# The last modulation piece moved between the two halves of the prompt's last projection, and one expert chunk moved ahead in the load queue

## The chip, the cores and the metric

The kernel runs on one core of one Trainium2 chip. The metric is the time of one execution on the device in microseconds. A run of the kernel before took 1682.85 us (median of 3 runs, 1682.35 to 1683.47).

## The reference

One layer of a hybrid backbone is computed in float32 for 128 prompt tokens and 256 sample tokens of width 1024:

```python
mod = silu(cond) @ w_ada + b_ada                  # six vectors of 1024 per condition
sh1, sc1, g1, sh2, sc2, g2 = split(mod, 6)
h = rmsnorm(x, g_pre_mix) * (1 + sc1) + sh1
y = (g_attn * (o_attn @ w_o_attn) + g_ssd * (o_ssd @ w_o_ssd)) @ w_out
x = x + g1 * rmsnorm(y, g_post_mix)
h = rmsnorm(x, g_pre_ffn) * (1 + sc2) + sh2
aff = softmax(h @ w_router)                       # 16 experts
gates, idx = top_k(aff.T, cap)                    # per expert 16 prompt and 32 sample tokens
ye = (silu(h[idx] @ w_gate) * (h[idx] @ w_up)) @ w_down * gates
x = x + g2 * rmsnorm(scatter_add(ye), g_post_ffn)
```

The attention and state-space branches that give `o_attn` and `o_ssd` come first and are not touched. The weights of the 16 experts, 24 MB for each, are read once.

## The kernel before

The program is written out by hand, one instruction stream per engine, with counting semaphores between them. TensorE (PE) does the products, VectorE (DVE) and ScalarE (ACT) take results out of PSUM, and the sync engine (SP) issues nearly all loads from one list: each load stands behind a wait until its buffer has been used, and a wait that isn't met holds all loads behind it. Mixer weights come in chunks of 1024 x 512 (2 MB) in a few slots, expert weights in chunks of the same size into the same memory.

Around the change the order on PE is: the output projection of the sample tokens (L807), then `mixer_out(0, 0)`, the first 512 output columns of the prompt's projection, with the transposes of the new sample x in between (`turn`); `router(1)` and `router(2)`, products with 16 columns for the two sample tiles; `mixer_out(0, 1)`, the other 512 columns, with the transposes of the sample affinities (`sample_affinity`) after its first two steps over k; `ada(11)`, the last of the twelve pieces of the modulation, a product of the conditions with a 2 MB chunk that gives only two rows and is therefore packed four to the array; then an index product, the transposes and the router of the prompt (`x_to_cm(0, ...)`, `router(0)`), `ada_cm(11)`, which turns the row of `ada(11)`, and the gathers of the tokens of the first four experts (`sample_part` and what follows). Then `first_expert` begins, its chunks 0 to 7 being gate and up by turns and chunks 8 to 11 down. Each float32 matmul of the code appears as two products in the trace, so `mixer_out` is sixteen products, four of them ahead of `sample_affinity`, and `ada(11)` is sixteen.

DVE does the routing of the samples meanwhile: it copies the turned affinities (L2497), finds the 32 best tokens of each expert in four rounds (`best`, L2441 to L2444), and spreads the indices (`columns`, L2449). Only then, in its program order, it goes on with the prompt: `y_mean(0)`, `gated(0, 1)`, `x_new(0)` (L2409).

ACT squares the two halves of the prompt's projection (`y_square`), which also frees their banks, and copies the row of `ada(11)` to SBUF (`late_row`). The four banks of this stage are taken in turn, and ACT's order of releases is the order in which PE filled them.

The buffer of the chunk `ada(11)` (`early_7`, named slot "c") is used again for chunk 7 of the first expert. SP's list in this stretch (L1364 to L1379): the chunk of `ada(11)`, a part of chunk 8, chunk 3 once the first output chunk is used, chunk 2 once the second one is used, the small part of chunk 0, the larger part of chunk 0 once the prompt's new x is written, then chunk 7, parts of 9 and 8, and the rest of 9 after the prompt's router. From chunk 10 on (L1380, `chunk_used_up`) each load waits for a chunk of the first expert to be used, and from the second expert on (L1398) 4 MB pairs wait for the units of the expert before.

Of the kernel before, what the change touches and what calls it, by code (L numbers as in the profile page):

```python
# [20 lines left out]
ACT = mybir.ActivationFunctionType  # L21
# [161 lines left out]
def build(nc, t_in, t_out, consts, scratch):  # L183
    ctx = ExitStack()
    with ctx:
# [4 lines left out]
        def sem(name):  # L190
            if name not in sems:
                sems[name] = ctx.enter_context(nc.semaphore(name))
            return sems[name]

        def at(kib, *shape):

            n = int(np.prod(shape))
            off = int(kib * 256)
            assert off + n <= 53184, (kib, shape)
            v = arena[:, off:off + n]  # L200
            if len(shape) == 1:
                return v
            names = "abcd"[:len(shape)]
            return v.rearrange(f"p ({' '.join(names)}) -> p {' '.join(names)}",
                               **{k: s for k, s in zip(names[1:], shape[1:])})
# [101 lines left out]
        early_7, early_8a, early_8b = at(178, KT, CW), at(194, 6, CW), at(130, 2, CW)  # L307
# [17 lines left out]
        late_row = at(160, CW)  # L325
# [54 lines left out]
        n_dispatch = len(beside_experts)  # L380
        beside_experts.update({(NE - 3 + n // 2, 1 + 3 * (n % 2)): ("gate", n) for n in range(4)})
        piece_no = {p: n for n, (_, p) in enumerate(sorted(beside_experts.items()))}

        def y_sq(t, half):
            n = {0: 44, 1: 28, 2: 30}[t] + half
            return stat[:, n:n + 1]
# [33 lines left out]
        def _(pe):  # L420
# [12 lines left out]
            def p_bank(k=1):  # L433

                n = n_p[0]
                n_p[0] += k
                if n + k > 4:
                    pe.wait_ge(sem("p_free"), n + k - 4)
                return psum[:, n % 4] if k == 1 else None

            def p_done(mm):
                mm.then_inc(sem("p_ready"), 1)

            def x_bank():

                n = n_x[0]
                n_x[0] += 1
                first, size, since = x_ring
                if n - since >= size:
                    pe.wait_ge(sem("x_free"), n - size + 1)  # L450
                return psum[:, first + (n - since) % size]
# [9 lines left out]
            def chunk(*key):  # L461

                n = chunk_no[key]
                slot = chunk_slot[n]
                pe.wait_ge(sem(f"w_in_slot{slot}"), 16 * (slot_load[n] + 1))
                return weight_slot[slot]

            def chunk_used(key, signal="p_ready", value=None):

                AT["chunk_end"][chunk_no[key]] = (signal, n_p[0] if value is None else value)  # L470
# [23 lines left out]
            def ada(n, b):  # L494


                w = chunk("ada", n)
                for k in range(KT):
                    q = k % 4
                    mm = pe.matmul(b[32 * q:32 * q + 32, :], cond[:, k, :], w[:, k, :], start=k < 4, stop=k >= 4,  # L500
                                   tile_position=(0, 32 * q))
                return mm
# [35 lines left out]
            b = x_bank()  # L538
# [6 lines left out]
            b = x_bank()  # L545
# [68 lines left out]
            b = x_bank()  # L614
# [4 lines left out]
            b = x_bank()  # L619
            mm = pe.matmul(b[:, 0:NT * 64], ones, tmp_a[:, :, :], start=True, stop=True)  # L620
            x_done(mm)
            for d, tri in ((0, tri_f), (1, tri_b)):
                b = x_bank()
# [38 lines left out]
            for u, (g, t) in enumerate(units):  # L662
# [9 lines left out]
                if t == 0:  # L672
                    for d in range(2):
                        pe.wait_ge(sem("xdec_ready"), 4 * g + d + 1)
                        pe.wait_ge(sem("x_free"), btm_at)
                        b = x_bank()
# [3 lines left out]
                if t == 1:  # L680
                    for d in range(2):
                        pe.wait_ge(sem("xdec_ready"), 4 * g + 2 + d + 1)
                        b = x_bank()
# [10 lines left out]
                b = x_bank()  # L694
# [6 lines left out]
                if t:  # L701
# [4 lines left out]
                    for d in range(2):  # L706
                        fresh = (t == 1) == (d == 0)
                        b = x_bank()
# [152 lines left out]
            for i in range(NA + 2):  # L861
# [20 lines left out]
                if 1 <= i <= NA:  # L882
                    h, t = pairs[i - 1]
                    pe.wait_ge(sem("x_free"), aT_at[i - 1])
                    b = x_bank()
# [37 lines left out]
            b = x_bank()  # L923
# [11 lines left out]
            def router(t):  # L935
                b = x_bank()
                for k in range(KT):
                    if k % 4 == 0:
                        pe.wait_ge(sem("x_free"), x2_at[t, k // 4])
                    mm = pe.matmul(b[:, 0:NE], x2T[:, k, t * P:(t + 1) * P], wr_scaled[:, min(t, 1), k, :],  # L940
                                   start=k == 0, stop=k == KT - 1)
                x_done(mm)
# [3 lines left out]
            def mixer_out(t, j, between={}):  # L946
                w_o = chunk("out", j)
                b = p_bank()
                for k in range(KT):
                    if k in between:  # L950
                        between[k]()
                    mm = pe.matmul(b[:, :], mergedT[:, k, t * P:(t + 1) * P], w_o[:, k, :],
                                   start=k == 0, stop=k == KT - 1)
                p_done(mm)
                AT["w_out"].append(n_p[0])
                if t == TILES[-1]:
                    chunk_used(("out", j))
# [31 lines left out]
            mixer_out(0, 0, {3: lambda: turn(1), 6: lambda: turn(2)})  # L989
            router(1)  # L990
            router(2)
            mixer_out(0, 1, {2: sample_affinity})
            p_done(ada(11, p_bank()))
            chunk_used(("ada", 11))
            ada_at.append(("p_free", n_p[0]))
            pe.wait_ge(sem("idx_ready"), 1)
            b = x_bank()
            x_done(pe.matmul(b[:, 0:GE * CAP_S], ones[0:NE, :], idx0_s[0:NE, :], start=True, stop=True))
# [15 lines left out]
            b = p_bank()  # L1014
# [4 lines left out]
            b = x_bank()  # L1019
            x_done(pe.matmul(b[:, 0:GE * CAP_P], ones[0:NE, :], idx0_p[0:NE, :], start=True, stop=True))  # L1020
            pe.wait_ge(sem("S0_ready"), 3)
            for half in range(2):
                b = p_bank() if half else x_bank()
# [269 lines left out]
        def _(sp):  # L1293
            sp.dma_start(x_cm.rearrange("p k n -> p (k n)"), t_in["x_cm"]).then_inc(sem("x_in"), 16)
            sp.dma_start(vecs, t_in["vectors"]).then_inc(sem("vec_in"), 16)
            def used(*key):
                name, value = AT["chunk_end"][chunk_no[key]]
                sp.wait_ge(sem(name), value)
# [28 lines left out]
            def load(n, s):  # L1327
                sp.dma_start(slots[s].rearrange("p k n -> p (k n)"), expert_w[n // EC, n % EC // 2, :, n % 2])\
                  .then_inc(sem(f"ff_slot{s}"), 16)

            def load_early(c, dst, k0, n=None):
                n_ = dst.shape[1]
                n = c if n is None else n
                sp.dma_start(dst.rearrange("p k n -> p (k n)"), expert_w[n // EC, n % EC // 2, :, n % 2, k0 * CW:(k0 + n_) * CW])\
                  .then_inc(sem(f"ff_early{c}"), 16)
# [29 lines left out]
            load_early(8, early_8a, 0)  # L1365
            used("out", 0)
            load(3, 2)
            used("out", 1)
            load(2, 1)
            load_early(0, early_0b, 6)  # L1370
            sp.wait_ge(sem("xnew_ready"), 6)
            load_early(0, early_0a, 0)
            used("ada", 11)
            load_early(7, early_7, 0)
            load_early(9, early_9a, 0)
            load_early(8, early_8b, 6)
            sp.wait_ge(sem("x_free"), AT["routed"])
# [149 lines left out]
        def _(act):  # L1527
# [3 lines left out]
            def p_take():  # L1531
                n = n_p[0]
                n_p[0] += 1
                act.wait_ge(sem("p_ready"), n + 1)
                return psum[:, n % 4]

            def p_free(ins):
                return ins.then_inc(sem("p_free"), 1)
# [81 lines left out]
            for q in range(2):  # L1620
                rows = slice(64 * q, 64 * q + 64)
                b = p_take()
# [54 lines left out]
            for dst in (v1, proj4, v5):  # L1677
                if dst is v5:
                    act.wait_ge(sem("ssd_over"), 1)
                for ct in range(4):  # L1680
                    b = p_take()
# [30 lines left out]
            for j in range(2):  # L1712
                b = p_take()
# [24 lines left out]
            for i in range(KT):  # L1738
                b = p_take()
# [10 lines left out]
            def y_square(t, j):  # L1750

                act.wait_ge(sem("p_free"), n_p[0])
                b = p_take()
                p_free(act.activation(ysq_out[:, j, :], b[:, :], ACT.Square, scale=D ** -0.5, accum_out=y_sq(t, j)))

            def x_square(t):

                m = TILES.index(t)
                act.wait_ge(sem("xnew_ready"), 2 * m + 2)
                if m:  # L1760
                    act.wait_ge(sem("xsq_ready"), m)
                act.activation(sq_out, x[:, t, :], ACT.Square, scale=D ** -0.5, accum_out=stat[:, 32 + t:33 + t])\
                   .then_inc(sem("xsq_ready"), 1)

            def l_exp(t):

                act.wait_ge(sem("lgm_ready"), TILES.index(t) + 1)
                act.activation(lg[:, t, :], lg[:, t, :], ACT.Exp, accum_out=l_sum[:, t:t + 1]).then_inc(sem("lge_ready"), 1)
# [9 lines left out]
            l_exp(1)  # L1778
            l_exp(2)
            y_square(0, 0)  # L1780
            y_square(0, 1)

            b = p_take()
            p_free(act.activation(late_row, b[:, :], ACT.Copy))
            x_square(0)

            def to_experts(half, cnd, o, cap):
# [923 lines left out]
```

## Time and profile before

| | |
|---|---|
| median of the runs shown | 1682.85 us (1682.35 to 1683.47) |
| the profiled execution | 1680.52 us |
| its span, first to last instruction | 1678.7 us |
| mean granted TensorE clock | 0.974 of full speed |
| busy: PE, DVE, ACT, POOL | 1516.8, 550.0, 333.6, 100.2 us |
| bytes moved | 512.44 MB, mean 305 GB/s |

The profile is of one execution, with times in microseconds from its first instruction. A row's engine is PE, PEld (weight load of PE), DVE, ACT, POOL or SP; L952 is line 952 of the kernel. The granted clock is 1.00 at 2.4 GHz and 0.50 at 1.2 GHz.

### The profile page before, as it was taken

How to read it: one execution, taken by the hardware profiler on the slowest of the kernel's cores; microseconds unless marked ns; L12 is line 12 of the kernel's file. 1: busy time of each engine (PE TensorE's matmuls, PEld its weight loads, DVE VectorE, ACT ScalarE, POOL GpSimd, SP SyncE). 2: the span in 40 equal slices, each digit the busy share in tenths (PEclk: the TensorE clock that was granted, in tenths of full speed). 3: DMA queues.
4: the chain of work that ended last, by engine and by line, in shares of the span. 5: the costliest groups of instructions: out<-in, count | busy, mean ns of one | idle time of the engine just before them, and what ended most of it. 6: DMA issues, size and time to landing. Idle time of an engine off the chain costs nothing.

```text
span 1678.7 us, 16208 instructions
## 1 busy us (share of the span) xinstructions
PE 1516.8 (90%) x6552; PEld 730.6 (44%) x6552; DVE 550.0 (33%) x1194; ACT 333.6 (20%) x873; POOL 100.2 (6%) x123
## 2 busy tenths in 40 slices
PE   7999999999999999999999887878887888988787
PEld 4555555579655555556433332222222222322233
DVE  3447888676445555571111110000100000101002
ACT  1446556420034332021100000000000000010101
POOL 0003222230000002000000000000000000000000
PEclk9999999999999999999999999989999998999999
DMA  8244433433224426649999999999999999999996
GB/s 364 101 165 151 150 126 126 156 132 151 75 113 185 167 101 252 250 186 402 420 425 430 435 426 436 427 433 431 431 431 431 432 431 431 430 431 430 433 427 255
DMA packets 30185, 512.44 MB, mean 305 GB/s; under 512 B 3568, under 2 KB 3952, under 8 KB 10016
## 3 DMA queue, kind: packets, MB, share of 16 engines
q1 hardware_dynamic: 24048, 490.67, 69.8%
q0 software_dynamic: 5920, 20.61, 3.7%
q8 instruction: 52, 0.85, 0.2%
q14 instruction: 21, 0.17, 0.0%
q10 hardware_dynamic: 144, 0.13, 0.0%
HBM read 506.59 MB, written 4.82 MB: 305 GB/s over the span
## 4 chain that ended last, share of the span: by engine, by line
PE 53%; DMA 31%; DVE 10%; ACT 3%; issue 2%; DVEq 0%; POOL 0%; SPq 0%; ACTq 0%; POOLq 0%
DMA arena<-in_expert_chunks 31%; PE psum L1173 15%; PE psum L787 7%; PE psum L477 5%; PE psum L722 3%; PE psum L807 3%; PE psum L1140 3%; PE psum L853 2%; PE psum L1193 2%; PE psum L488 2%; ACT arena L1658 1%; DVE arena L2086 1%; PE psum L566 1%; PE psum L500 1%; PE psum L529 1%
## 5 line engine op out<-in xcount | busy, mean ns | idle before, releaser
L1173 PE MATMUL psum<-arena 128*64 128x512 f32 x1856 | 436.4, 625 | 77.8 <-DMA arena<-in_expert_chunks 77.8
L1173 PEld LDWEIGHTS psum<-arena 128*64 128x64 f32 x1856 | 139.8, 144 | 360.2 <-issue 295.1
L1193 PE MATMUL psum<-arena 128*64 128x512 f32 x896 | 207.8, 618 | 47.2 <-DMA arena<-in_expert_chunks 46.4
L2615 DVE TENSOR_TENSOR arena<-arena,psum 128x512 f32<-128x512 f32 x30 | 20.6, 688 | 424.2 <-PE psum L1173 402.3
L477 PE MATMUL psum<-arena 128*128 128x384 f32 x448 | 148.4, 487 | 0.0
L1193 PEld LDWEIGHTS psum<-arena 128*64 128x64 f32 x896 | 65.7, 142 | 181.5 <-issue 120.2
L787 PE MATMUL psum<-arena 128*128 128x384 f32 x384 | 127.9, 486 | 0.0
L1815 ACT ACTIVATE arena<-psum 32x512 f32<-32x512 f32 (+1 forms) x70 | 38.2, 546 | 421.7 <-PE psum L1193 390.1
L477 PEld LDWEIGHTS psum<-arena 128*128 128x128 f32 x448 | 84.0, 190 | 57.7 <-issue 3.9
L2621 DVE COPY arena<-psum 128x512 f32<-128x512 f32 x30 | 20.8, 692 | 248.9 <-PE psum L1183 248.9
L488 PE MATMUL psum<-arena 128*128 128x512 f32 x224 | 98.1, 592 | 0.0
L1429 POOL TENSOR_TENSOR arena<-arena 128x1 f32<-128x1 f32 x45 | 24.9, 554 | 1208.0 <-DVE arena L2669 841.2
L1835 ACT ACTIVATE arena<-psum 128x512 f32<-128x512 f32 x30 | 17.9, 597 | 393.2 <-PE psum L1173 367.7
L787 PEld LDWEIGHTS psum<-arena 128*128 128x128 f32 x384 | 71.7, 191 | 46.0 <-issue 1.5
L722 PE MATMUL psum<-arena 128*128 128x192 f32 x448 | 73.4, 326 | 1.0 <-DVE arena L2173 1.0
L722 PEld LDWEIGHTS psum<-arena 128*128 128x128 f32 x448 | 72.8, 190 | 1.7 <-issue 1.7
L488 PEld LDWEIGHTS psum<-arena 128*128 128x128 f32 x224 | 42.1, 190 | 50.7 <-issue 50.7
L1646 ACT ACTIVATE arena<-arena 128x128 f32<-128x128 f32 x192 | 57.2, 386 | 0.0
L807 PE MATMUL psum<-arena 128*128 128x512 f32 x112 | 48.8, 593 | 0.0
L1140 PE MATMUL psum<-arena 128*64 128x256 f32 x384 | 44.2, 390 | 0.9 <-DVE arena L2597 0.5
L853 PE MATMUL psum<-arena 128*128 128x384 f32 x128 | 42.0, 487 | 0.4 <-DVE arena L2311 0.4
L529 PE MATMUL psum<-arena 128*128 128x128 f32 (+1 forms) x218 | 38.4, 282 | 2.7 <-DVE arena L2141 1.1
(331 smaller groups left out, 1413.1 us busy)
## 6 DMA issues: line engine op xcount, KB each, us to landing
arena<-in_expert_chunks SPq DMA_DIRECT2D x81, 4096.0 KB, 21.9
arena<-in_mixer_chunks SPq DMA_DIRECT2D x39, 2048.0 KB, 8.4
arena<-in_expert_chunks SPq DMA_DIRECT2D x24, 2048.0 KB, 12.6
arena<-cs_rows POOLq DMA_DIRECT2D x24, 512.0 KB, 4.8
arena<-in_expert_chunks SPq DMA_DIRECT2D x8, 1024.0 KB, 17.7
arena<-in_expert_chunks SPq DMA_DIRECT2D x2, 1536.0 KB, 13.5
arena<-in_mixer_chunks SPq DMA_DIRECT2D x2, 1024.0 KB, 23.3
arena<-in_h_cm POOLq DMA_DIRECT2D x8, 256.0 KB, 3.1
```

What stands on the lines that cost most here:

```text
L477: mm = pe.matmul(b[:, 0:NTOK], w[:, k, ct * P:(ct + 1) * P], h1T[:, k, :], start=k == 0, stop=k == KT - 1)
L488: mm = pe.matmul(b[:, :], h1T[:, k, t * P:(t + 1) * P], w[:, k, :], start=k == 0, stop=k == KT - 1)
L529: mm = pe.transpose(b[0:width, at_:at_ + rows], src, ident[0:rows, 0:rows])
L722: mm = pe.matmul(psum[:, bank, 0:HT], w[:, k, ct * P:(ct + 1) * P], b[:, k, :], start=k == 0, stop=k == KT - 1)
L787: mm = pe.matmul(b[:, 0:NTOK], w[:, k, n % 4 * P:(n % 4 + 1) * P], h1T[:, k, :], start=k == 0, stop=k == KT - 1)
L807: mm = pe.matmul(b[:, :], a[:, k, :], w[:, k, :], start=k == 0, stop=k == 3)
L853: mm = pe.matmul(psum[:, o_bank[ct], 0:NTOK], w[:, k, ct % 4 * P:(ct % 4 + 1) * P], oTa[:, k, :], start=k == 0, stop=k == KT - 1)
L1140: mm = pe.matmul(psum[HALF * q:HALF * (q + 1), bank, 0:2 * P], src[:, k0 + k, :], w_k[:, 2 * P * q:2 * P * (q + 1)], start=bool(opens and ...
L1173: mm = pe.matmul(psum[HALF * q:HALF * (q + 1), hidden_banks(e, u)[up], :], x_in[:, k, :], w_k, start=k == 0, stop=k == KT - 1, tile_positi ...
L1193: mm = pe.matmul(psum[HALF * q:HALF * (q + 1), 5 + e % 2, :], hT[:, KT * u + k, :], w[q][:, k, :], start=bool(not u and k == 0), stop=bool ...
L1646: last = act.activation(e_, e_, ACT.Identity, scale=-1.0, bias=cs[:, t, 32 * d + 8 * g + h:32 * d + 8 * g + h + 1])
L1815: cp = act.activation(dst[CAP_S * i:CAP_S * (i + 1), c0 + q * width:c0 + (q + 1) * width], psum[HALF * q + lo:HALF * q + lo + CAP_S, bank, ...
```

## The change

In PE's stream `ada(11)` stands before `mixer_out(0, 1)` instead of after it. In ACT's stream the copy of its row stands before the square of the second half instead of after it, as the banks are now filled in that order. In SP's list chunk 7 of the first expert, with its wait for `ada(11)`, stands right behind chunk 3, ahead of the wait for the second output chunk. No instruction is added or removed.

```diff
--- before.py
+++ after.py
@@ -989,10 +989,10 @@
             mixer_out(0, 0, {3: lambda: turn(1), 6: lambda: turn(2)})
             router(1)
             router(2)
-            mixer_out(0, 1, {2: sample_affinity})
             p_done(ada(11, p_bank()))
             chunk_used(("ada", 11))
             ada_at.append(("p_free", n_p[0]))
+            mixer_out(0, 1, {2: sample_affinity})
             pe.wait_ge(sem("idx_ready"), 1)
             b = x_bank()
             x_done(pe.matmul(b[:, 0:GE * CAP_S], ones[0:NE, :], idx0_s[0:NE, :], start=True, stop=True))
@@ -1365,13 +1365,13 @@
             load_early(8, early_8a, 0)
             used("out", 0)
             load(3, 2)
+            used("ada", 11)
+            load_early(7, early_7, 0)
             used("out", 1)
             load(2, 1)
             load_early(0, early_0b, 6)
             sp.wait_ge(sem("xnew_ready"), 6)
             load_early(0, early_0a, 0)
-            used("ada", 11)
-            load_early(7, early_7, 0)
             load_early(9, early_9a, 0)
             load_early(8, early_8b, 6)
             sp.wait_ge(sem("x_free"), AT["routed"])
@@ -1778,10 +1778,10 @@
             l_exp(1)
             l_exp(2)
             y_square(0, 0)
-            y_square(0, 1)
-
             b = p_take()
             p_free(act.activation(late_row, b[:, :], ACT.Copy))
+            y_square(0, 1)
+
             x_square(0)
 
             def to_experts(half, cnd, o, cap):
```

## Rows read from the trace of the kernel before

**Rows 1.** Page, part 4: the chain that ended last, by engine

```profile
PE 53%; DMA 31%; DVE 10%; ACT 3%; issue 2%; DVEq 0%; POOL 0%; SPq 0%; ACTq 0%; POOLq 0%
```

**Rows 2.** Busy time by stretch: stretch, length, engines, clock, DMA share, GB/s

```profile
738.50:744.50 6.00, 6.00 (x19) 2.45 (x21) 5.11 (x19) 0.28 (x1) 0.00 (x0) 1.00 0.00 0
...
744.00:767.00 23.00, 20.30 (x158) 15.07 (x159) 11.56 (x45) 8.34 (x20) 1.63 (x3) 0.93 0.94 388
767.00:769.00 2.00, 2.00 (x22) 1.45 (x20) 0.42 (x1) 0.38 (x1) 0.31 (x1) 1.00 0.42 98
...
838.00:842.00 4.00, 4.00 (x16) 1.49 (x18) 1.36 (x2) 0.00 (x0) 0.00 (x0) 1.00 0.80 287
...
769.00:1660.00 891.00, 762.70 (x3468) 271.47 (x3464) 76.68 (x126) 59.69 (x113) 0.20 (x1) 0.96 1.00 429
```

**Rows 3.** SP's waits, 640 to 860: us in total, times, longest

```profile
SPq L1328 <- PE psum L1140: 39.3, 8, 16.1
```

**Rows 4.** Timeline of SP: start, duration, what it issued

```profile
744.16 0.33 SPq L1328 DMA_DIRECT2D arena<-in_expert_chunks  x1
...
767.82 0.33 SPq L1328 DMA_DIRECT2D arena<-in_expert_chunks  x1
...
838.01 0.33 SPq L1398 DMA_DIRECT2D arena<-in_expert_chunks  x1
```

**Rows 5.** Timeline of PE: start, duration, products, idle before

```profile
731.61 3.68 PE L940 MATMUL psum<-arena 128*128 128x16 f32 x32
735.13 3.62 PE L952 MATMUL psum<-arena 128*128 128x512 f32 x4
...
738.81 5.32 PE L952 MATMUL psum<-arena 128*128 128x512 f32 x12
744.06 1.92 PE L500 MATMUL psum<-arena 128*32 128x512 f32 x16
...
746.99 1.32 PE L529 MATMUL psum<-arena 128*128 128x128 f32 x8 [0.59 <-DVE arena L2409]
749.11 1.93 PE L940 MATMUL psum<-arena 128*128 128x16 f32 x16 [0.80 <-DVE arena L2420]
...
759.02 15.67 PE L1140 MATMUL psum<-arena 128*64 128x256 f32 x128 [0.42 <-DVE arena L2537]
...
774.99 7.13 PE L1140 MATMUL psum<-arena 128*64 128x256 f32 x64
```

**Rows 6.** Chain that ended last, in order of time: start, duration, what

```profile
739.01 0.42 DVE arena L2497
...
745.35 0.13 DVE arena L2399
...
746.18 1.42 DVE arena L2409 x2
...
753.13 2.68 PE psum L985 x24
```

**Rows 7.** Timeline of DVE and ACT, 736 to 745

```profile
736.68 0.24 DVE L2435 TENSOR_SCALAR arena<-arena 128x16 f32<-128x16 f32 x1
...
739.01 0.41 DVE L2497 COPY arena<-psum 16x256 f32<-16x256 f32 x1 [1.26 <-PE psum L529]
...
744.22 0.60 ACT L1754 ACTIVATE arena<-psum 128x512 f32<-128x512 f32 x1 [7.20 <-PE psum L952]
```

**Rows 8.** Granted clock (third number from the end), by half microseconds

```profile
734.50:735.00 0.50, 0.50 (x7) 0.50 (x6) 0.00 (x0) 0.13 (x2) 0.47 (x1) 1.00 1.07 459
...
735.50:736.00 0.50, 0.50 (x1) 0.11 (x1) 0.43 (x3) 0.00 (x0) 0.00 (x0) 0.50 0.69 295
...
738.50:739.00 0.50, 0.50 (x4) 0.39 (x3) 0.00 (x0) 0.00 (x0) 0.00 (x0) 1.00 0.01 0
...
759.00:759.50 0.50, 0.47 (x3) 0.34 (x5) 0.50 (x1) 0.50 (x3) 0.00 (x0) 0.50 0.76 328
...
762.50:763.00 0.50, 0.50 (x8) 0.38 (x6) 0.00 (x0) 0.00 (x0) 0.00 (x0) 1.00 1.01 426
```

## The prediction

> **What bounds the kernel now.** I read the views in the order of the groups. The chain of waits gives TensorE (PE) 53% of the span and the expert weights' transfers 31% [rows 1]. So the kernel has two regimes, and the busy times by stretch place the border: from 769 us to 1660 us the transfer engines are busy throughout at 429 GB/s, while before that they stand idle from 738.5 to 744.5 (share 0.00), thin out from 767 to 769 (0.42) and dip from 838 to 842 (0.80) [rows 2]. After 842 the end is set by bytes. Before it, what counts is what ends those holes. SP's longest wait on the first expert is 16.1 us, for PE [rows 3]: `load(10)` goes out at 767.82, when expert 0 has used chunk 1, and the first pair load at 838.01, when expert 1 has used its last gate/up unit [rows 4]. Both wait for PE's progress, none for earlier bytes. From 759.02 on no idle time ahead of an expert product in PE's rows is put down to a transfer; the first one waits for DVE [rows 5]. So a shift of PE's first expert goes through to the end, microsecond for microsecond, and a byte that lands earlier than needed buys nothing.
>
> Back from 759.02 the chain runs over DVE: copying the sample affinities (739.01), the four rounds of top-k up to 745.35, the prompt's residual `x_new(0)` (746.18), then PE's gathers [rows 6]. DVE had been idle 1.26 us before that copy, waiting for PE's affinity transposes, although the affinities were written at 736.92 [rows 7]. The transposes stand behind the first four products of `mixer_out(0, 1)`, which took 3.62 us because the granted clock was 0.50 then [rows 5, 8]. That is where this change puts sixteen more products.
>
> **PE's move.** `ada(11)` leaves its place after `mixer_out(0, 1)` (744.06, sixteen products, 1.92 us) for the place before it [rows 5]. What it leaves is no path: PE is next released there by DVE's `x_new(0)` after 0.59 us of idle [rows 5], and the index product that stood behind `ada(11)` is read by DVE only after `x_new(0)`. Removed: 0. What it enters is the path. The products of `ada(11)` fall on the half clock (1.2 GHz) that begins with the routers' end at 735 and is back at 2.4 GHz by 738.5 to 739 [rows 8]. At full clock sixteen of them take 1.92 us and four wide products 1.77 (twelve took 5.32) [rows 5], so I size them as four wide products at half clock too: 3.6 us, the very stretch that the four of `mixer_out` fill now. These four then run at full clock, and the transposes come 1.77 us later. I take +1.8 us. From both sides: if `ada(11)` doesn't stretch at half clock, it is done at 737.0, some of the four run in the rest of the slow stretch, and the cost is about +1.0; if it doesn't bring the clock back, the four still take 3.6 us, and the cost is +3.6. Below nothing is excluded: work is only put ahead of the transposes.
>
> The Trainium skill (TensorE: Matmul & The Clock Gate, "Measured speedup vs the span model") gives less for packing narrow products than the four used here: 3.07 times for four row tiles, 2.38 for three column tiles. By 3.07 `ada(11)` would take 4.5 us at half clock and the sum would be about +2.7. The trace disagrees: sixteen in 1.92 us against 0.44 for one wide product is nearly four at a time, and the measurement decides.
>
> **What follows on PE, ACT and DVE.** The rest of `mixer_out(0, 1)` ends at 745.9 instead of 744.1. ACT's square of that tile takes 0.6 us (744.22 before) [rows 7]: done near 746.6. DVE's top-k, itself 1.8 later, ends at 747.15, so it still is the later of the two, with some 0.5 us to spare; without that cover the cost would be what the square ends later. ACT's copy of the modulation row moves from the prompt's second square's back to its front, near 738.7, where ACT is idle until 744 [rows 7]; what is queued behind it, the square, has no input before 745.9. Cost 0. PE's wait for a bank asks only that the result four banks back has been read, which is the case before 735. Cost 0. `ada_cm(11)`, the transposes of the row, keeps its place. Then `x_new(0)`, the prompt's transposes, router, top-k and gathers follow as before: shift +1.8 at 759.02, hence 760.8.
>
> **SP's move.** One instruction moves, the 2.10 MB load of chunk 7 into the buffer of `ada(11)`; it passes the wait for the second output chunk, `load(2, 1)`, both parts of chunk 0 and the wait for the new x. Its own wait ends near 738.7, in the idle stretch of the transfer engines [rows 2], so it keeps nothing behind it: `load(2, 1)` waits for `mixer_out(0, 1)` in any case and goes out at 745.9 instead of 744.16 [rows 4]. Chunk 7 fills 4.9 of the six idle microseconds (2.10 MB at 429 GB/s). Gain, 0: PE needs chunk 7 at about 786 (chunks 4 and 5 run for 7.13 us from 774.99 [rows 5], then 6, then 7), and `load(10)` behind the whole group waits for PE. What becomes late: chunk 2 and chunk 0, 4.19 MB from 745.9 at the 388 GB/s of 744 to 767 [rows 2], are in at 756.7, four microseconds before the first expert at 760.8. The queue then runs dry at about 763.5 instead of 767 and starts again at 769.6: the hole of 767 to 769 grows to some six microseconds. The hole is moved, not closed.
>
> **The first expert's clock.** PE's first 128 expert products took 15.67 us, twice 64 took 14.26 [rows 5]: the clock was 0.50 from 759.0, after narrow gathers and waits, to about 762.4 [rows 8]. With everything 1.8 us later, this slow stretch may fall elsewhere. Bounds: -1.4 us if it goes, 0 if it stays; a second one further forward is a rival below. I take 0, as the work just ahead of it is the same.
>
> **Sum.** +1.8 - 0 + 0 + 0 = +1.8 us. The profiled execution took 1680.52 us (span 1678.7, and 1.8 around it), so it would be 1682.3; the median of the runs is 2.3 above it, so I forecast 1684.6 us, between 1683.6 and 1686.2 by the bounds of the first term with the clock unchanged.
>
> **Rivals.**
> *The clock gives it back.* The same delay, but the first expert starts at full clock: +1.8 - 1.4 = +0.4, 1683.2 us. For it: the slow stretch started 0.05 us before the expert's first product [rows 5, 8], so a small shift decides. Against: the narrow gathers ahead of it are unchanged.
> *The clock takes more.* `ada(11)` doesn't lift the clock (+3.6, 1686.5), or its old place, now some 3 us with only two index products between the end of `mixer_out(0, 1)` and `x_new(0)`, lets it fall again. Then the prompt's router (1.93 us) doubles: +3.7, 1686.6; and if that lasts over the gathers' 24 products (2.68 us on the chain [rows 6]), +6.4, 1689.2. For it: both falls in these rows came after narrow products and short waits [rows 5, 8]. Against: the emptied stretch is shorter than that of the two routers' 16-column products (3.68 us) before the fall at 735 [rows 5]. The Trainium skill (TensorE: Matmul & The Clock Gate, "Why this matters for your kernels") warns that idle gaps between bursts of matmuls drop the clock, and by it this rival would be likelier. The rows neither bear that out nor deny it: the gaps in this stretch are 0.8 us at most.
> *The other side: bytes were the bound.* If the first expert, or `load(10)`, were held by bytes still queued, chunk 7's 4.9 us in the idle stretch would bring the whole stream forward: 1682.85 - 4.9 = 1678.0 us. It decides as soon as PE waits for a transfer between 759 and 838. Against it: the 16.1 us of SP's wait and the thin 767 to 769. That chunk 7 doesn't get into the idle stretch I exclude: its wait ends 5 us before the next load's.
> *No shift at all*, if DVE had other reason to be late at 739: 1682.9.
>
> **How the numbers follow.** Forecast 0.50, clock gives back 0.18, takes more 0.20, bytes 0.08, no shift 0.04. A measurement here tells about 0.2% from no change, 3.4 us: within it are the forecast, the give-back, no shift and the smallest quarter of "takes more", 0.77 in all; slower 0.15; faster 0.08. The range 1682.0 to 1687.2 holds all but the bytes and the larger half of "takes more".
>
> **What would show it.** Right: the affinity copy on DVE at about 740.8 with a longer wait for PE ahead of it; chunk 7 issued near 738.7 and transfers in the stretch idle before; `load(10)` about 1.8 us later with a longer hole before it; everything after 842 shifted alike. Wrong: `load(10)` earlier than 767.8, a PE wait on a transfer in the first expert, or an affinity copy that hasn't moved.

## The result and the profile after

The changed kernel took 1684.66 us (median of 21 runs, 1683.12 to 1688.93), the kernel before, beside it, 1682.45 us (21 runs, 1679.73 to 1685.05). The ratio is 1.0015 with a 95% interval of 1.0009 to 1.0021, that is +2.5 us (1.5 to 3.5): slower by a little, and within the 0.2% that the text above calls no change. The forecast was +1.8 us and 1684.6.

The profiled execution took 1684.79 us, its span is 1683.0 us. PE's timeline in it (start, duration, products, idle before), to be laid beside [rows 5]:

```profile
732.27 3.75 PE L940 MATMUL psum<-arena 128*128 128x16 f32 x32
735.96 3.44 PE L500 MATMUL psum<-arena 128*32 128x512 f32 x16
739.33 1.98 PE L952 MATMUL psum<-arena 128*128 128x512 f32 x4
...
741.37 5.32 PE L952 MATMUL psum<-arena 128*128 128x512 f32 x12
...
749.55 1.97 PE L529 MATMUL psum<-arena 128*128 128x128 f32 x8 [1.10 <-DVE arena L2409]
751.67 3.57 PE L940 MATMUL psum<-arena 128*128 128x16 f32 x16 [0.16 <-DVE arena L2420]
...
757.88 3.64 PE L985 MATMUL psum<-arena 128*128 128x128 f32 x24
...
764.74 14.03 PE L1140 MATMUL psum<-arena 128*64 128x256 f32 x128 [0.42 <-DVE arena L2537]
```

The sixteen products of `ada(11)` (L500) take the half-clock stretch, 3.44 us against a forecast of 3.6, and the four wide ones run after them in 1.98. From the routers' start to the prompt's transposes (L529) it is 17.28 us; before it was 15.38 [rows 5], so +1.9. Then comes what the sum did not have: the prompt's router takes 3.57 us (1.93 before), and from the transposes to the first expert it is 15.19 us (12.03 before): +3.2. The first 128 expert products take 14.03 us (15.67 before): -1.6. The remaining 0.66 us lies ahead of the change: the routers start at 732.27 and not at 731.61.

DVE's copy of the turned affinities, and ACT's two movers, from their timelines:

```profile
741.57 0.41 DVE L2497 COPY arena<-psum 16x256 f32<-16x256 f32 x1 [3.08 <-PE psum L529]
...
739.48 0.60 ACT L1782 ACTIVATE arena<-psum 128x512 f32<-128x512 f32 x1 [1.72 <-PE psum L500]
746.78 0.60 ACT L1754 ACTIVATE arena<-psum 128x512 f32<-128x512 f32 x1 [6.71 <-PE psum L952]
```

The wait for PE ahead of that copy grew from 1.26 us [rows 7] to 3.08. ACT copies the modulation row in the middle of a pause, and squares the second half behind it.

What SP issued (chunk 7, chunk 2, chunk 10, first pair), then the busy time by stretch (last two numbers: DMA share and GB/s):

```profile
739.47 0.33 SPq L1334 DMA_DIRECT2D arena<-in_expert_chunks  x1
746.71 0.33 SPq L1328 DMA_DIRECT2D arena<-in_expert_chunks  x1
771.90 0.33 SPq L1328 DMA_DIRECT2D arena<-in_expert_chunks  x1
842.08 0.33 SPq L1398 DMA_DIRECT2D arena<-in_expert_chunks  x1
```

```profile
738.50:744.50 6.00, 6.00 (x22) 2.42 (x15) 2.73 (x10) 0.60 (x1) 0.00 (x0) 0.95 0.73 268
...
764.50:772.50 8.00, 7.76 (x72) 6.25 (x74) 1.29 (x8) 2.82 (x6) 0.31 (x1) 1.00 0.02 8
...
769.00:1660.00 891.00, 759.05 (x3473) 271.85 (x3469) 76.52 (x127) 60.00 (x114) 0.52 (x2) 0.96 1.00 428
```

Chunk 7 goes out 7.2 us ahead of chunk 2, and the stretch that was idle carries 268 GB/s. The hole before `load(10)` has become eight microseconds with a share of 0.02 (two with 0.42 before [rows 2]). `load(10)` itself is 4.08 us later than the 767.82 of [rows 4], the first pair load 4.07, the span 4.3. From 769 on they carry 428 GB/s, as before (429). The hole was moved.

The granted clock (third number from the end) shows where the extra time on PE is:

```profile
748.50:749.00 0.50, 0.00 (x0) 0.00 (x0) 0.40 (x2) 0.00 (x0) 0.17 (x1) 1.00 0.53 164
...
749.50:750.00 0.50, 0.45 (x2) 0.46 (x3) 0.50 (x1) 0.00 (x0) 0.00 (x0) 0.50 1.14 492
...
759.00:759.50 0.50, 0.50 (x4) 0.50 (x4) 0.45 (x3) 0.00 (x0) 0.00 (x0) 0.50 1.10 467
...
760.00:760.50 0.50, 0.50 (x7) 0.50 (x6) 0.43 (x3) 0.50 (x3) 0.00 (x0) 1.00 1.08 459
```

From about 749.3 to 759.5, over the prompt's transposes, router and gathers, PE ran at 1.2 GHz. In the profile of before that stretch was at full clock, and the first expert's start was at half [rows 8]:

```profile
749.50:750.00 0.50, 0.50 (x7) 0.50 (x6) 0.12 (x2) 0.00 (x0) 0.30 (x1) 1.00 1.18 492
753.50:754.00 0.50, 0.50 (x7) 0.50 (x6) 0.47 (x3) 0.00 (x0) 0.00 (x0) 1.00 1.10 451
```

### The profile page after: what moved, and what is told of

Its sections match the earlier page's. It is cut to its first block, busy times and chain, and to the rows that moved or that the text cites. A ratio compares the mean times of both kernels' runs of the same rounds, so it can differ in the third digit from the quotient of the medians.

```text
span 1683.0 us, 16208 instructions
## 1 busy us (share of the span) xinstructions
PE 1516.3 (90%) x6552; PEld 734.2 (44%) x6552; DVE 550.1 (33%) x1194; ACT 333.4 (20%) x873; POOL 100.1 (6%) x123
## 4 chain that ended last, share of the span: by engine, by line
PE 52%; DMA 33%; DVE 10%; ACT 3%; issue 2%; SPq 0%; DVEq 0%; POOL 0%; ACTq 0%
DMA arena<-in_expert_chunks 32%; PE psum L1173 15%; PE psum L787 7%; PE psum L477 5%; PE psum L722 3%; PE psum L807 3%; PE psum L1140 3%; PE psum L853 2%; PE psum L1193 2%; PE psum L488 2%; DMA arena<-in_mixer_chunks 2%; ACT arena L1658 1%; DVE arena L2086 1%; PE psum L500 1%; PE psum L529 1%
## 5 line engine op out<-in xcount | busy, mean ns | idle before, releaser
L1429 POOL TENSOR_TENSOR arena<-arena 128x1 f32<-128x1 f32 x45 | 24.8, 552 | 1210.3 <-DVE arena L2669 841.4
L529 PE MATMUL psum<-arena 128*128 128x128 f32 (+1 forms) x218 | 39.1, 287 | 2.8 <-DVE arena L2141 1.2
## 6 DMA issues: line engine op xcount, KB each, us to landing
arena<-in_expert_chunks SPq DMA_DIRECT2D x81, 4096.0 KB, 21.9
```

The source lines that it names most:

```text
L529: mm = pe.transpose(b[0:width, at_:at_ + rows], src, ident[0:rows, 0:rows])
```

## The experiments

Two theories were tried. *Path*: the end is set by PE's way to the first expert, `ada(11)` lengthens it by standing ahead of the affinity transposes, and an early chunk 7 is worth nothing; its rival is that *bytes* bind. *Clock*: a large part of the cost is the emptied gap after `mixer_out(0, 1)`, in which the clock falls. Changes against the kernel before, in microseconds, are worked out from the ratios and their intervals.

| run | ratio (95%) | us |
|---|---|---|
| the change | 1.0015 (1.0009 to 1.0021) | +2.5 |
| e1, PE and ACT part alone | 1.0010 (1.0002 to 1.0019) | +1.7 |
| e2, SP part alone | 1.0042 (1.0029 to 1.0055) | +7.1 |
| e3, the change, affinities first | 1.0014 (1.0005 to 1.0022) | +2.4 |
| e4, the change, gap filled | 1.0013 (1.0004 to 1.0021) | +2.2 |
| e5, before, one copy of `ada(11)` ahead | 1.0009 (1.0000 to 1.0018) | +1.5 |
| e6, before, gap emptied | 0.9996 (0.9987 to 1.0005) | -0.7 |
| e7, before, four copies ahead | 1.0045 (1.0031 to 1.0058) | +7.6 |
| e8, before, affinities one step earlier | 1.0002 (0.9993 to 1.0011) | +0.3 |

**e1, the part on PE and ACT alone.** SP's list is that of the kernel before (the diffs of e1, e3 and e4 are against the changed kernel, the others against the kernel before):

```diff
+            used("out", 1)
+            load(2, 1)
+            load_early(0, early_0b, 6)
+            sp.wait_ge(sem("xnew_ready"), 6)
+            load_early(0, early_0a, 0)
             used("ada", 11)
             load_early(7, early_7, 0)
-            used("out", 1)
-            ...
```

> PE's and ACT's part of the change alone; chunk 7 is loaded where the kernel before loads it. Path theory: the products of ada(11) ahead of the affinity transposes are the whole cost, so this is slower than before by the same 1.8 us (1 to 3.6), load(10) goes out some 2 to 4 us later than at 767.8, and the hole in the transfers before it is shorter than with the whole change. Bytes theory: with chunk 7 back behind chunk 0, the transfers end later, so this is 3 us or more slower than the whole change.

It cost +1.7 us (0.3 to 3.2), not to be told from the whole change. Its profile has `load(10)` at 770.69, and the stretches of the transfers (share and GB/s last) are those of before, idle first and then busy nearly up to it:

```profile
738.50:744.50 6.00, 6.00 (x17) 2.62 (x16) 4.16 (x15) 0.35 (x1) 0.00 (x0) 1.00 0.11 46
763.00:770.50 7.50, 7.08 (x67) 5.66 (x68) 1.47 (x8) 2.57 (x5) 0.00 (x0) 1.00 0.71 294
```

So putting chunk 7 back cost nothing that can be measured. The bytes theory wanted 3 us more than the whole change, which is outside the interval: the early bytes were worth nothing, as the path theory has it.

**e2, SP's part alone.** `ada(11)` stays behind `mixer_out(0, 1)`, chunk 7 and its wait go ahead of chunk 2:

```diff
+            used("ada", 11)
+            load_early(7, early_7, 0)
             used("out", 1)
             load(2, 1)
             ...
-            used("ada", 11)
-            load_early(7, early_7, 0)
```

> SP's part of the change alone: ada(11) stays after mixer_out(0, 1), and chunk 7 with its wait is put ahead of chunk 2 and chunk 0. Its wait then ends only at 746, so chunk 7, 2 and 0 (6.3 MB from 746, at 388 GB/s 16 us) bring chunk 0 in near 762, 3 us after the 759.0 at which the first expert could start. Path theory: PE waits for a transfer there for the first time, and the kernel is about 3 us slower than before; this shows what bytes cost once the margin is gone. If transfers were the bound everywhere, the order alone would change nothing: 0 us, and load(10) as before.

The direction was right, the size not: +7.1 us (4.9 to 9.3). SP sits on its wait until 750.08, then chunk 0 is the last of four loads, and for the first time an expert product waits for a transfer (PE's timeline):

```profile
762.98 2.00 PE L1026 MATMUL psum<-arena 128*128 128x64 f32 x16 [0.44 <-DVE arena L2526]
768.77 16.62 PE L1140 MATMUL psum<-arena 128*64 128x256 f32 x128 [3.79 <-DMA arena<-in_expert_chunks]
```

Beside these 3.79 us the clock fell again during the wait: PE was at half clock from 767.2 to 774.1, and the first 128 products took 16.62 us instead of 14.03. Bytes do bind once the margin (four microseconds in the change, by the prediction's estimate) is gone; and in this profile the wait cost more than its length.

**e3, the change with the affinity transposes directly behind `ada(11)`.**

```diff
-            mixer_out(0, 1, {2: sample_affinity})
+            mixer_out(0, 1, {0: sample_affinity})
```

> The whole change, but the affinity transposes stand right behind ada(11), ahead of all of mixer_out(0, 1). Path theory: DVE's copy of the affinities comes 1.8 us earlier than with the whole change, at the same distance from the routers' end as before (about 3.5 us), top-k ends that much earlier, and then the square of the prompt's second half, not top-k, is the later by about 1 us: the time falls to between before and before + 1 us, 1 to 2 us better than the whole change. If the transposes' place is not what costs, the time stays at that of the whole change (+2.2 us over before).

The time stayed at +2.4 us (0.8 to 3.7), above the 0 to 1 that the path theory expected of it, though the interval reaches into that, and as its rival had it. In the profile the transposes did come sooner, 5.5 us after the routers' start (8.9 with the change), but DVE then waits for ACT's square of the second half, which no longer ends before top-k:

```profile
738.55 0.38 PE L529 MATMUL psum<-arena 128*16 128x128 f32 x2
738.77 7.03 PE L952 MATMUL psum<-arena 128*128 128x512 f32 x16
...
746.62 0.21 DVE L2399 TENSOR_SCALAR arena<-arena 128x1 f32<-128x1 f32 x1 [1.25 <-ACT arena L1754]
```

Two ways meet at `x_new(0)`: affinities and top-k on DVE, and the end of `mixer_out(0, 1)` with its square. In the kernel before they are half a microsecond apart, and `ada(11)` ahead of `mixer_out(0, 1)` delays both. Relieving one brings up the other. The profile of e1 is the fair one to compare, since both had no half clock between 725 and 745 us and 10.2 us of it after: there the affinity transposes come 1.7 us later than in e3 (7.24 and 5.52 us after the routers' start), the prompt's transposes only 0.3 us (15.64 and 15.31). I had set what then remains at 1 us; in time it can't be told from the whole.

**e4, the change with the gap filled** by products into a bank that is overwritten later:

```diff
+            first_bank = p_bank()
+            for h in range(2):
+                pe.matmul(first_bank[:, h * 2 * P:(h + 1) * 2 * P], ident, cst[:, 0:2 * P], start=True, stop=True)
             pe.wait_ge(sem("idx_ready"), 1)
             ...
+            for h in range(2):
+                pe.matmul(first_bank[:, h * 2 * P:(h + 1) * 2 * P], ident, cst[:, 0:2 * P], start=True, stop=True)
             x_to_cm(0, 0)
```

> The whole change, with four extra float32 products of 128x256 (two before the index product, two after it, 0.85 us each pair at full clock) that write a bank which the gathers overwrite later; they fill the stretch that ada(11) left between mixer_out(0, 1) and x_new(0). Clock theory: the clock no longer falls to 0.50 at the prompt's transposes, so the prompt's router takes 1.9 us and not 3.6, and the first expert starts about 3 us earlier than in the profile of the changed kernel; the end gains less, 0 to 2 us, if the clock then falls at the first expert's start as before. Rival: the gap has nothing to do with the fall; the router still takes 3.6 us, and the extra products change the time by 0.

In the profile the clock theory holds: the router is back at 1.93 us and the first expert starts 13.07 us after the transposes instead of 15.19.

```profile
752.93 1.32 PE L529 MATMUL psum<-arena 128*128 128x128 f32 x8
755.06 1.93 PE L940 MATMUL psum<-arena 128*128 128x16 f32 x16 [0.80 <-DVE arena L2424]
...
766.00 14.03 PE L1144 MATMUL psum<-arena 128*64 128x256 f32 x128 [0.42 <-DVE arena L2541]
```

In time it is not shown: +2.2 us against +2.5 for the change, with intervals of a microsecond or more each way. In this execution the half clock after the routers lasted about twice as long (6.8 us) as in the first profiles of before and after (3.4), and ate the gain (the transposes come at 744.55, 10.5 us after the routers' start).

**e5, a copy of `ada(11)` ahead, the original left in the gap**, and **e7, four copies:**

```diff
+            pe.wait_ge(sem("p_free"), n_p[0] - 3)
+            for _ in range(1):                 # e7: range(4)
+                ada(11, psum[:, n_p[0] % 4])
             mixer_out(0, 1, {2: sample_affinity})
```

> The kernel before, with ada(11) done twice: a copy ahead of mixer_out(0, 1), whose result is overwritten, and the original in its old place. This is the delay of the affinity transposes without the emptied gap. If the delay of the transposes is the cost of the change (path theory, the term of +1.8), this is +1.8 us (1 to 3.6) like the change. If the emptied gap and the clock's fall in it are most of the cost (clock theory), the prompt's router stays at 1.9 us in the profile and the time is nearer to before than the change is, +0 to +1.

> The kernel before with four copies of ada(11) ahead of mixer_out(0, 1) and the original in its place: the delay of the transposes made four times as large. Path theory: four times 1.75 us at full clock, so DVE's copy of the affinities, load(10) and the end all come 7 us later (6 to 9 with a part of it at half clock). If the transfers, or another engine, covered delays of this size, the end would move by clearly less than load(10)'s delay, by 0 to 3 us.

One copy cost +1.5 us (0.0 to 3.0), four +7.6 (5.2 to 9.8): in keeping with the 1.8 and 7 of the path theory, and nothing absorbs a delay of the size of four. For one copy the interval begins at no change, and its profile does not show the delay by itself:

```profile
732.60 3.64 PE L940 MATMUL psum<-arena 128*128 128x16 f32 x32
736.17 1.92 PE L500 MATMUL psum<-arena 128*32 128x512 f32 x16
738.02 1.98 PE L952 MATMUL psum<-arena 128*128 128x512 f32 x4
...
748.24 1.32 PE L529 MATMUL psum<-arena 128*128 128x128 f32 x8 [0.59 <-DVE arena L2412]
```

In this execution the clock did not fall after the routers. The copy took 1.92 us and the four wide products 1.98 instead of the 3.62 of before [rows 5], so that the prompt's transposes come 15.64 us after the routers' start, only 0.3 us more than the 15.38 of before. With one copy the prompt's router took 2.37 us, part of it at half clock although the gap was full. In the profile with four copies the first pair load comes at 844.04, and the span is 1685.4, again 841.4 us more.

**e6, the gap emptied and nothing put ahead.**

```diff
-            p_done(ada(11, p_bank()))
+            w11 = chunk("ada", 11)
+            p_done(pe.matmul(p_bank()[:, 0:2 * P], ident, w11[:, 0, 0:2 * P], start=True, stop=True))
```

> The kernel before, with the sixteen products of ada(11) replaced in their old place by two products of 256 columns (0.4 us instead of 1.9; this leaves out the last modulation piece). Nothing stands ahead of the transposes, work is only taken out of the gap. Path theory: PE waited there for DVE anyway, so 0 us. Clock theory: the clock falls to 0.50 in the emptied gap, the prompt's router takes 3.6 us, the first expert starts about 3 us later, of which 1.4 to 1.6 come back in its first 128 products: +1.5 us, slower although work was removed.

It was -0.7 us (-2.2 to +0.8). The clock theory's +1.5 is outside the interval: an emptied gap by itself is no cost that can be measured. The router did take 3.12 us in the profile, but the kernel before has such executions too, as e9 and e11 show (3.56 and 2.42 us).

**e8, the affinities one step earlier.**

```diff
-            mixer_out(0, 1, {2: sample_affinity})
+            mixer_out(0, 1, {1: sample_affinity})
```

> The kernel before with the affinity transposes after the first step of mixer_out(0, 1) instead of the second: two products fewer ahead of them, all else as before. Path theory: DVE's copy of the affinities comes up to 1.7 us earlier (at half clock; 0.4 if the clock is up, since then the affinities themselves are waited for); but mixer_out(0, 1) still ends at 744.1 and the square behind it at 744.8, so x_new(0) gains 0.5 us at most and the time is within 0 to -0.6 us of before. If the transposes' place alone set the time, -1.7 us.

+0.3 us (-1.2 to +1.9): no gain, in keeping with the second way to `x_new(0)`. No run gave a version measurably faster than the kernel before.

**e9 to e12, two further profiles of each of the two kernels, unchanged.**

> The kernel before, unchanged, profiled again. Path theory: the end is where it is because of the first pair load, so the span is that load's issue plus 841 us here too (840.7 to 841.4), and the pair load comes 70.2 us after load(10), whatever the clock did. Clock as scatter (the falls lie elsewhere in each execution of the same program): the half-clock stretch at the first expert's start (128 products in 15.7 us) is not there again or lies over the router and the gathers, and load(10) is 1 to 3 us later than 767.8. If the falls belong to the program's order, they are where they were: 735 to 738.5 and 759 to 762.4 counted from the same products.

> The changed kernel, unchanged, profiled again. Path theory: span = first pair load + 841 us and 70.2 us from load(10) to that load. Clock as scatter: the distance from the routers' start to load(10), 39.6 us in the first profile, is 37 to 40 here. If the emptied gap makes the clock fall each time, the prompt's router takes 3.5 us again and the distance is 39.6 again.

> The kernel before, a third time. As for the second look: span = first pair load + 841 us; the distance from the routers' start to load(10), 36.2 us in the first profile, scatters by the clock between 35 and 38.

> The changed kernel, a third time. Span = first pair load + 841 us. Over the three looks at each kernel, the distance from the routers' start to load(10) is longer with the change by 1 to 3 us in the mean (forecast 1.8).

From each profile: routers' start (R), the prompt's transposes (X), `load(10)`, the first pair load, the span; and the time at half clock between 725 and 745 us and after 745 us (to 780), added up from the granted clock of quarter microseconds.

| profile | R | R to X | X to load(10) | R to load(10) | pair load | span less pair load | half clock to 745 | half clock after 745 |
|---|---|---|---|---|---|---|---|---|
| before | 731.61 | 15.38 | 20.83 | 36.21 | 838.01 | 840.7 | 3.4 | 3.4 |
| before, e9 | 732.52 | 15.38 | 21.77 | 37.15 | 839.86 | 840.8 | 3.4 | 6.8 |
| before, e11 | 732.40 | 16.73 | 21.85 | 38.58 | 841.17 | 841.1 | 6.8 | 6.8 |
| after | 732.27 | 17.28 | 22.35 | 39.63 | 842.08 | 840.9 | 3.4 | 10.2 |
| after, e10 | 731.91 | 17.29 | 22.51 | 39.80 | 841.89 | 840.8 | 3.4 | 10.2 |
| after, e12 | 733.85 | 18.89 | 22.86 | 41.75 | 845.78 | 841.3 | 6.8 | 10.2 |

From the timelines of PE and SP: the first expert and `load(10)` in the second profile of before, and the whole way in the third profile of after, where the end of the routers, all of `ada(11)` and a part of the four wide products ran at half clock:

```profile
762.52 14.03 PE L1140 MATMUL psum<-arena 128*64 128x256 f32 x128 [0.42 <-DVE arena L2537]
...
769.67 3.78 SPq L1328 DMA_DIRECT2D arena<-in_expert_chunks  x2
```

```profile
733.85 4.43 PE L940 MATMUL psum<-arena 128*128 128x16 f32 x32
738.22 3.64 PE L500 MATMUL psum<-arena 128*32 128x512 f32 x16
741.79 2.73 PE L952 MATMUL psum<-arena 128*128 128x512 f32 x4
...
754.87 3.57 PE L940 MATMUL psum<-arena 128*128 128x16 f32 x16 [0.45 <-DVE arena L2420]
...
768.44 14.03 PE L1140 MATMUL psum<-arena 128*64 128x256 f32 x128 [0.42 <-DVE arena L2537]
...
775.60 0.33 SPq L1328 DMA_DIRECT2D arena<-in_expert_chunks  x1
```

Three things follow. The span is the first pair load plus 840.7 to 841.3 us in all six, and that load comes 70.2 us after `load(10)`: everything happens before it. The way from R to `load(10)` is 37.3 us in the mean of three before and 40.4 after, of which R to X, the delay, has +2.0 and X to `load(10)`, the clock, +1.1. X to `load(10)` goes by the half clock in every profile but that of e2, in which PE waited for bytes: 20.2 to 20.8 us with 3.4 us at half clock after 745 (before, e4, e7), 21.8 to 21.9 with 6.8 (e5, e6, e8, e9, e11), 22.35 to 22.86 with 10.2 (after, e10, e12, e1, e3). And the falls of the clock do not belong to the program alone: the half-clock stretch at the first expert's start, which I had read in the one profile of before, is in neither of its other two. Two forecasts of these runs were missed by a little: e11's distance of 38.58 lies above its 35 to 38, and the mean of +3.1 above e12's 1 to 3. In e10 and e12 the prompt's router took 3.57 us again, as the theory of the emptied gap had it; e10's 39.80 us fits that theory and the scatter alike.

## Why the prediction was right

*The two regimes.* Shown. The end followed the first pair load to within 0.7 us, from the kernel before to four copies of `ada(11)`, and e1 shows that the early bytes carry no gain.

*The term of +1.8.* The mechanism was right for the profiles in which the clock falls at the routers' end: sixteen products ahead of the affinity transposes, at half clock, in the stretch of the four wide ones. It measured +1.9, +1.9 and +2.2 at the prompt's transposes (first profile against first, second against second, third against third: 17.28 - 15.38, 17.29 - 15.38, 18.89 - 16.73). Each pair also has the same time at half clock up to 745 us, so the scatter of the clock does not enter these differences. Alone, in e5, the delay cost +1.5 us of time (0.0 to 3.0). What the prediction did not foresee is that this fall can be missing: in the profiles of e1, e3, e5 and e7 PE was at full clock there, and the sixteen products took 1.92 us in e1, e3 and e5. No profile of before shows that stretch at full clock, so what the move costs without that fall is shown by no profile.

*The cover of 0.5 us between the square and top-k.* Right: the square begins at 746.78 and takes 0.60 us; the copy that starts top-k is 2.56 us later than before, which puts its end near 747.9. e3 shows what lies under it. The prediction treated the square as a side matter; it is a second limit that `ada(11)` delays as much.

*SP's move, 0.* Right in each part: chunk 7 out 0.8 us later than forecast, mostly because the routers started 0.66 us later, chunk 2 out at 746.71, the hole larger, no wait for bytes.

*The first expert's clock, 0.* This step failed. It rested on one profile of before, in which the first expert began at half clock. In all three profiles of the change that stretch was gone (-1.6), and PE was instead at half clock over router and gathers (+3.2 against that profile, 15.19 to 12.03). Both clock rivals happened at once and partly cancelled: +1.1 us in the mean of three profiles each. The time agrees to 0.1 us with a sum in which this term is zero; the profiles add up to +3.1, the timed runs to +2.5 (1.5 to 3.5). The base helped too: the forecast counted from 1682.85 us, and beside the change the kernel before took 1682.45. So the agreement is closer than the reasons were, and that much of it is luck.

*What stays open.* Whether the emptied gap is what lengthened the half clock. With `ada(11)` moved and the gap left empty it was 10.2 us in all five profiles (the three after, e1, e3); with the gap filled 3.4 to 6.8 in the seven others that nothing else disturbs (three before, e4, e5, e7, e8). In the five it began within 0.9 us of the prompt's transposes, in the seven about 2 us or more after them. But e6, with the gap nearly empty, had 6.8 and lost no time, and filling it in e4 gained none that could be measured. The Trainium skill (TensorE: Matmul & The Clock Gate, "Why this matters for your kernels") warns of idle gaps between bursts of matmuls, longer ones than PE's two waits in the change (1.28 and 1.10 us, before and after the index product); the five and seven profiles agree in direction, the times of e4 and e6 do not bear it out.

## What to carry to other kernels

Ask of an idle stretch of the transfers what ends it. If the next load waits for an engine's progress, a load moved into the stretch only makes the following hole longer, and the work moved to allow it has to be paid for when it lands on the way of that engine. Before a wait is relieved, look for the second way into the same instruction, since a tie within half a microsecond hides it.

## What the runs showed of the hardware

The granted clock of one program fell at different places in each execution: three profiles of the kernel before had 3.4, 6.8 and 6.8 us at half clock after 745 us, and the way from the routers to `load(10)` took 36.2 to 38.6 us. The fall at the routers' end, 3.4 or 6.8 us long in ten of the fourteen profiles, was missing in four (e1, e3, e5, e7). A clock stretch read in one profile need not be a property of the kernel: until several profiles agree on it, what it costs belongs into the range, not into the sum. And the wait for bytes of 3.79 us in e2 was followed by 5.3 us at half clock, which made it 6.4 us (3.79 and 16.62 - 14.03).
